# Squares of the residual stream summed on VectorE before one product with ones, and the modulation blocks behind it

## The chip, the cores and the metric

The kernel runs on one core of one Trainium2 chip. The metric is the device time of one execution in microseconds (us). TensorE, VectorE, ScalarE, GpSimd and SyncE are called PE, DVE, ACT, POOL and SP, as in the profile. All data are float32.

## The reference, cut to what matters

The network has four blocks over 512 tokens of width 1024: a sparse-attention and convolution layer and a latent-attention layer, each with a squared-relu MLP behind it, and then two layers (differential attention, neighbourhood attention) whose normed input is scaled and shifted by a modulation, over 512 tokens and, in the first, 256 context tokens beside them. Each of the four sublayers of the first part ends in a residual step, after which the next norm begins:

```
x = x + _rms_norm(mix, norm_mix_post[layer])        # post norm and residual
hn = _rms_norm(x, norm_ffn_pre[layer])              # pre norm of the next sublayer
# _rms_norm: x * rsqrt(mean(x * x over the 1024 features) + 1e-6) * gain
```

The modulation is independent of x: `silu(c) @ mod_w + mod_b` and the same of `c_ctx`, for two layers of 3072 columns. The kernel computes it as 48 blocks of 128 columns and spreads these over the four residual steps.

## The kernel before, in words

Features lie on the 128 partitions, tokens along the free dimension. The residual stream is `xT`, 8 tiles (`KT = 8`) of 128 features x 512 tokens, with the context's 256 tokens behind them (`TT = 768`). `hT` has the same shape and holds the normed input, or the output of a sublayer. Weights come through a ring of eight slabs of 512 KB, each with a semaphore for its arrival (`slab_in`) and one for its last use (`slab_done`); SP waits for the latter before it loads the slab anew, strictly in the order of the program.

A norm sums squares over partitions, so the sum is a product with a matrix of ones: ACT squares the tiles into `sqb` (in the tensor `arena`), PE adds up `ones @ sqb[k]` over k in one bank of PSUM, ACT takes the root (`act_std`, line 278), DVE the reciprocal (`dve_rs`, line 283), and DVE multiplies (`dve_scaled`, line 289). A matrix product in float32 shows two records on PE in the trace, so one 128x512 product with ones is two records of line 398, and one modulation block (8 products with 2 columns each) is 16 records of line 1187.

Each engine has its own list of instructions and works through it in order; semaphores join them. There is no planner: the order is that of the functions called in each engine's block at the end of `program`. Around a residual step r it is

* PE: the sublayer's last linear (`pe_linear`, its statistic's product at line 334), then `pe_residual`, then the next sublayer's products (line 326 for the MLP's first linear `up0` and `up1`, line 1030 for the latent attention, line 1349 for the differential attention).
* ACT: `act_mix` of the linear (squares at line 352, copy at 353), then `act_residual`: root of the post norm, the eight squares of `xT` as its tiles come (line 265), root of the pre norm.
* DVE: `dve_sumsq` (line 342: here the squares of the post norm are already added on DVE before one product with ones), then `dve_residual`: reciprocal, then for each tile the scaled output (line 409) and the addition to `xT` (line 414), one tile apart; then the pre norm's reciprocal and scaling, and `dve_mod_out`, which waits for the last modulation block and adds the bias (line 1197).
* SP: the loads of the modulation's slabs (`sp_mod`), then those of the next sublayer.

`MODS = [0, 11, 22, 33, 48]` (line 1158) says which of the 48 blocks belong to which of the four steps: 11, 11, 11 and 15. In `pe_residual` five of them stand ahead of the sum, one behind the second, fourth and sixth tile's product with ones, and the last three (in the fourth step seven) behind the eighth. In the fourth step (`res3`) the norm covers 768 tokens (`c = TT`), so each tile has a 512-column and a 256-column product; its scaling is not `dve_scaled` but `dve_modulated` (lines 1240 to 1249), which works over all tiles twice, and PE waits for all of it and for `md_b` (the modulation written out) before it goes on (lines 2042, 2043).

Of the kernel before, what the change touches and what calls it, by code (L numbers as in the profile page):

```python
# [16 lines left out]
ALU = mybir.AluOpType  # L17
# [4 lines left out]
S = 512  # L22
C = 256
TT = S + C
DM = 1024
KT = DM // P
# [71 lines left out]
def program(nc, d, out):  # L98
    ctx = ExitStack()
    with ctx:  # L100
        def sb(name, shape, dt=F32):
            return ctx.enter_context(nc.sbuf_tensor(name, shape, dt))

        def sem(name):
            return ctx.enter_context(nc.semaphore(name))
# [9 lines left out]
        rs = sb("rs", [P, TT])  # L115
# [4 lines left out]
        def bk(i):  # L120
            return bank[i // 2][:, i % 2, :]

        ident, ones, b64 = (cst[:, c:c + P] for c in (C_ID, C_ONE, C_B64))
# [5 lines left out]
        def part(a, n):  # L129
            return arena[:, a:a + n]  # L130
# [33 lines left out]
        def arrived(eng, phase, s, i):  # L164
            eng.wait_ge(slab_in[s], i * 16 + 16 * (before[phase][s] + 1))
# [73 lines left out]
        def dve_start(dve):  # L239
            for g in range(12):  # L240
                t, k = g // 2, 4 * (g % 2)
                dve.wait_ge(x_t, g + 1)
                dve.tensor_copy(xT[:, k:k + 4, P * t:P * t + P],
                                bk(g % 4).rearrange("p (j n) -> p j n", j=4)).then_inc(x_ev, 1)

        n_sq, n_sum, n_std, n_rs, n_out, r_x, n_acc = (
            sem("norm_" + x) for x in ("sq", "sum", "std", "rs", "out", "x", "acc"))

        class Norm:

# [5 lines left out]
        def spans(c):  # L258
            return [(0, S)] + ([(S, c)] if c > S else [])
# [21 lines left out]
        def dve_rs(dve, nm, c):  # L281
            dve.wait_ge(n_std, nm.i + 1)
            dve.reciprocal(rs[:, 0:c], rs[:, 0:c]).then_inc(n_rs, 1)
            dve.wait_ge(n_rs, nm.i + 1)

        def dve_scaled(dve, src, gain, dst, c):

            for k in range(KT):
                dve.scalar_tensor_tensor(out=dst[:, k, 0:c], in0=src[:, k, 0:c], scalar=gain[:, k:k + 1],
                                         in1=rs[:, 0:c], op0=ALU.mult, op1=ALU.mult).then_inc(n_out, 1)  # L290

        sqb = part(0, KT * TT).rearrange("p (k n) -> p k n", k=KT)
# [98 lines left out]
        def pe_residual(pe, r, c):  # L391

            first, last = MODS[r.i], MODS[r.i + 1]
            pe_mod(pe, r.i, first, first + 5)
            for k in range(KT):
                pe.wait_ge(n_sq, r.pre.k + k + 1)
                for j, (a, z) in enumerate(spans(c)):
                    m = pe.matmul(bk(6 + j)[:, 0:z - a], ones, sqb[:, k, a:z], start=k == 0, stop=k == KT - 1)
                if k == KT - 1:
                    m.then_inc(n_sum, 1)  # L400
                elif k % 2:
                    pe_mod(pe, r.i, first + 5 + k // 2, first + 6 + k // 2)
            pe_mod(pe, r.i, first + 8, last)

        def dve_residual(dve, r, g_post, g_pre, c):
            dve_rs(dve, r.post, S)
            for k in range(KT + 1):
                if k < KT:
                    dve.scalar_tensor_tensor(out=hT[:, k, 0:S], in0=hT[:, k, 0:S],
                                             scalar=gains[:, g_post, k:k + 1], in1=rs[:, 0:S],  # L410
                                             op0=ALU.mult, op1=ALU.mult).then_inc(n_out, 1)
                if k > 0:
                    dve.wait_ge(n_out, r.post.k + k)
                    dve.tensor_tensor(xT[:, k - 1, 0:S], xT[:, k - 1, 0:S], hT[:, k - 1, 0:S], ALU.add)\
                        .then_inc(r_x, 1)
            if g_pre is not None:
                dve_rs(dve, r.pre, c)
                dve_scaled(dve, xT, gains[:, g_pre, :], hT, c)
# [213 lines left out]
        def dve_topk(dve):  # L632

            n = [0]

            def link(ins, wait=True):
                n[0] += 1
                ins.then_inc(tk, 1)
                if wait:
                    dve.wait_ge(tk, n[0])  # L640
            dve.wait_ge(i_acc, 54)
            for t in (1, 2, 3):
                link(dve.tensor_tensor(WK[t], score[t], cz[:, 512 - P * (t + 1):512], ALU.add), t == 3)
            start = n[0]

            def body(i):
                dve.wait_ge(tk, i * 3 + start)
                apart(dve)
                for t in (1, 2, 3):
                    dve.max(best[:, t - 1, :], WK[t]).then_inc(am, 1)  # L650
                for t in (1, 2, 3):
                    dve.wait_ge(am, i * 3 + t)
                    apart(dve)
                    dve.match_replace(WK[t], best[:, t - 1, :], WK[t], TAKEN).then_inc(tk, 1)
            loop(dve, 0, TOPK // 8, body)
            n[0] = start + 3 * (TOPK // 8)
            dve.wait_ge(tk, n[0])
            for t in (1, 2, 3):
                dve.tensor_scalar(amask[t], WK[t], -2.0e38, NEG, ALU.is_gt, ALU.mult).then_inc(am, 1)
# [334 lines left out]
        def dve_att0(dve):  # L994
            dve.wait_ge(am, 51)
            run_pairs(att0, "dve", dve)
# [172 lines left out]
        def mod_slot(b, n):  # L1169

            i = n - MODS[b]
            return (f"mod{b}", i) if i < SLOTS else (f"mod{b}b", i - SLOTS)
# [6 lines left out]
        def pe_mod(pe, b, n0, n1):  # L1179

            if n0 == 0:
                pe.wait_ge(md_c, 3)
            for n in range(n0, n1):
                phase, s = mod_slot(b, n)
                arrived(pe, phase, s, 0)
                for k in range(KT):
                    mm = pe.matmul(bk(5)[:, 2 * n:2 * n + 2], ring[s][:, k, :], cc[:, k, :],
                                   start=k == 0, stop=k == KT - 1, skip_group_check=True)
                mm.then_inc(slab_done[s], 1)
# [706 lines left out]
        res0, res1, res2, res3 = res  # L1896
# [99 lines left out]
        @block.sync  # L1996
        def _(sp):
            sp_start(sp)
            sp_positions(sp, tab0)
            sp_index(sp)  # L2000
            sp_att0(sp)
            sp_linear(sp, wout0)
            sp_mod(sp, 0)
            sp_linear(sp, up0)
            sp_linear(sp, down0)
            sp_mod(sp, 1)
            sp_low(sp)
            sp.wait_ge(n_out, res1.pre.k)
            sp_positions(sp, tab1)
            sp_att1(sp)  # L2010
            sp_linear(sp, wout1)
            sp_mod(sp, 2)
            sp_linear(sp, up1)
            sp_linear(sp, down1)
            sp_mod(sp, 3)
            sp_dif(sp)
            sp_linear(sp, wout2)
            sp_nat(sp)
            sp_linear(sp, wout3)

            sp_out(sp)
# [61 lines left out]
        @block.vector  # L2083
        def _(dve):
            dve_start(dve)
            dve_tables(dve, tab0, 0)
            dve.wait_ge(small_in, SMALL)
            dve_rs(dve, pre0, S)
            dve_scaled(dve, xT, gains[:, 0, :], hT, S)
            dve_index(dve)  # L2090
            dve_topk(dve)
            dve_conv(dve)
            dve_att0(dve)
            dve_mod(dve)
            dve_sumsq(dve, wout0)
            dve_residual(dve, res0, 2, 4, S)
            dve_mod_out(dve, 0)
            dve_square(dve, up0)
            dve_sumsq(dve, down0)
            dve_residual(dve, res1, 6, 1, S)  # L2100
            dve_mod_out(dve, 1)
            dve_tables(dve, tab1, 1)
            dve_low(dve)
            run_pairs(att1, "dve", dve)
            dve_sumsq(dve, wout1)
            dve_residual(dve, res2, 3, 5, S)
            dve_mod_out(dve, 2)
            dve_gsc(dve, 0, 6)
            dve_square(dve, up1)
            dve_sumsq(dve, down1)  # L2110
            dve_residual(dve, res3, 7, None, S)
            dve_modulated(dve, res3.pre, 0, 0)
            dve_mod_out(dve, 3)
            dve_gsc(dve, 1, 10)
            dve.wait_ge(ds["ax"], 16)
            run_dif(dve_dif, dve)
            dve_gated(dve, gated2)
            dve_modulated(dve, pre9, 1, 16)
            dve_nat(dve)
            dve_gated(dve, gated3)  # L2120

            dve_out_all(dve)
# [35 lines left out]
```

## Time and profile before

| | |
|---|---|
| median of 3 runs | 4206.31 us (4205.41 to 4209.82) |
| the profiled execution | 4209.42 us |
| its span in the profile | 4207.8 us |
| mean granted clock of PE | 0.965 of full |
| PE busy | 3910.8 us, 93% |
| PE's weight loads busy | 2173.3 us, 52% |
| DVE busy | 1720.9 us, 41% |
| ACT busy | 1133.2 us, 27% |
| DMA | 245.84 MB, mean 58 GB/s |

Times inside the profile count from the start of the span. Busy time of PE includes matmuls whose ends are modelled, so a busy PE need not be at its peak. The column PEclk is the share of the full clock that was granted to PE in a stretch. Instructions of loops and helpers bear the line of the helper.

### The profile page before, as it was taken

The page shows a single profiled execution, that of the slowest core. Times are in us where ns is not written, and L with a number is a line of the kernel's source. Part 1 is how long each engine was busy: PE and PEld are TensorE (multiplying, and loading weights), DVE is VectorE, ACT ScalarE, POOL GpSimd, SP SyncE. Part 2 cuts the span into 40 slices and gives each one's busy share as a digit, 9 for nine tenths or more (in the row PEclk, how much of TensorE's full clock was granted, in tenths as well). Part 3 has the DMA queues.
Part 4 walks back from the last instruction along what each step waited for, and adds up shares of the span by engine and source line. Part 5 has one row for each costly group of instructions (what it writes and reads, how often), then busy time and mean ns, then how long its engine had stood idle before and what let it go on. Part 6 is the DMA issues. An engine that isn't in the chain of part 4 may idle for free. (4 is left out here: it accounts for less than half of the span.)

```text
span 4207.8 us, 40999 instructions
## 1 busy us (share of the span) xinstructions
PE 3910.8 (93%) x14714; PEld 2173.3 (52%) x14714; DVE 1720.9 (41%) x3022; ACT 1133.2 (27%) x2031; POOL 143.1 (3%) x227
## 2 busy tenths in 40 slices
PE   6998999998889999999999999999697999999989
PEld 2455544444445444466656565656354555555554
DVE  3743210003552000035666666666403555555540
ACT  1112100001331000012434343434200444554430
POOL 6500000000000000000000000000000000000000
PEclk8998899998998999989999999999899999999999
DMA  7521322222012322231101010101011112211111
GB/s 153 131 70 51 100 77 78 75 80 55 24 45 69 98 78 75 75 110 31 31 29 34 26 35 25 35 25 35 10 50 50 48 55 58 57 55 55 55 38 55
DMA packets 456402, 245.84 MB, mean 58 GB/s; under 512 B 44256, under 2 KB 448352, under 8 KB 456320
## 3 DMA queue, kind: packets, MB, share of 16 engines
q1 hardware_dynamic: 420384, 216.15, 18.0%
q0 software_dynamic: 14144, 28.36, 2.5%
q10 hardware_dynamic: 21792, 0.22, 0.4%
q8 instruction: 54, 0.88, 0.1%
q14 instruction: 28, 0.23, 0.0%
HBM read 229.83 MB, written 14.80 MB: 58 GB/s over the span
## 5 line engine op out<-in xcount | busy, mean ns | idle before, releaser
L326 PE MATMUL bank<-big,ring 128*128 128x512 f32 (+1 forms) x2048 | 829.3, 568 | 13.6 <-DVE big L1613 8.4
L873 PE MATMUL bank<-hT,ring 128*128 128x512 f32 (+1 forms) x1664 | 633.2, 530 | 23.3 <-DVE hT L1248 19.8
L326 PEld LDWEIGHTS bank<-big,ring 128*128 128x128 f32 x2048 | 390.2, 191 | 451.2 <-issue 427.9
L1349 PE MATMUL bank<-hT,ring 128*128 128x512 f32 (+1 forms) x1536 | 521.8, 491 | 21.0 <-DVE big L1601 16.3
L873 PEld LDWEIGHTS bank<-hT,ring 128*128 128x128 f32 x1664 | 310.6, 191 | 300.4 <-issue 269.1
L326 PE MATMUL bank<-hT,ring 128*128 128x512 f32 x1024 | 444.3, 597 | 0.0
L1349 PEld LDWEIGHTS bank<-hT,ring 128*128 128x128 f32 x1536 | 287.6, 190 | 250.8 <-issue 213.0
L326 PEld LDWEIGHTS bank<-hT,ring 128*128 128x128 f32 x1024 | 196.2, 192 | 246.6 <-issue 244.5
L778 ACT ACTIVATE arena<-bank 128x512 f32<-128x512 f32 (+2 forms) x224 | 118.3, 528 | 464.3 <-PE bank L771 464.2
L342 DVE TENSOR_TENSOR arena<-arena 128x512 f32<-128x512 f32 x28 | 19.4, 692 | 536.0 <-ACT arena L352 536.0
L375 DVE TENSOR_TENSOR big<-arena 128x512 f32 x64 | 44.3, 693 | 397.6 <-ACT arena L365 397.6
L1344 PE MATMUL bank<-ring,hT 128*128 128x128 f32 x1536 | 182.2, 277 | 15.5 <-DVE arena L1568 15.5
L1344 PEld LDWEIGHTS bank<-ring,hT 128*128 128x128 f32 x1536 | 179.1, 193 | 30.4 <-DVE arena L1568 17.1
L1574 DVE RECIPROCAL rs<-rs 128x768 f32<-128x768 f32 x32 | 158.5, 4953 | 68.7 <-ACT rs L1469 68.7
L746 DVE CUSTOM_DVE_ANT_0 arena<-bank,big 128x512 f32<-128x512 f32 (+2 forms) x152 | 101.3, 666 | 202.5 <-PE bank L726 202.5
L755 ACT ACTIVATE arena<-arena,cols 128x512 f32<-128x512 f32 (+2 forms) x224 | 145.5, 650 | 89.7 <-DVE cols L749 88.7
L1443 ACT ACTIVATE arena<-bank,cols 128x768 f32<-128x768 f32 x128 | 114.1, 896 | 173.8 <-DVE cols L1542 173.6
L352 ACT ACTIVATE arena<-bank 128x512 f32<-128x512 f32 (+1 forms) x32 | 19.1, 597 | 523.8 <-PE bank L326 523.8
L365 ACT ACTIVATE arena<-bank 128x512 f32<-128x512 f32 x64 | 38.2, 597 | 420.3 <-PE bank L326 420.3
L771 PE MATMUL bank<-cst,arena 128*128 128x128 f32 x752 | 129.4, 288 | 17.4 <-DVE arena L763 12.3
L726 PE MATMUL bank<-arena 64*128 64x256 f32 (+7 forms) x704 | 137.3, 439 | 6.9 <-issue 4.0
L1863 POOL DMA_DIRECT2D big<-bias_d x16 | 13.3, 831 | 3802.4 <-DVE big L1878 3048.7
(223 smaller groups left out, 4382.7 us busy)
## 6 DMA issues: line engine op xcount, KB each, us to landing
ring<-in_mlp_w SPq DMA_DIRECT2D x128, 512.0 KB, 3.8
ring<-in_a_w_in SPq DMA_DIRECT2D x64, 512.0 KB, 4.0
ring<-in_b_w_in SPq DMA_DIRECT2D x64, 512.0 KB, 4.1
ring<-in_mod_w SPq DMA_DIRECT2D x48, 512.0 KB, 3.7
ring<-in_even_w_in SPq DMA_DIRECT2D x32, 512.0 KB, 4.0
bias_d<-tb POOLq DMA_DIRECT2D x96, 128.0 KB, 3.5
big<-bias_d POOLq DMA_DIRECT2D x16, 768.0 KB, 5.4
ring<-in_a_w_out SPq DMA_DIRECT2D x16, 512.0 KB, 3.6
```

Of the source, the lines that this page charges most:

```text
L326: mm = pe.matmul(bk(m % 2 + 2 * j)[:, 0:z - a], ring[s][:, k, :], ln.rhs(g * KT + k, a, z), start=g == 0 and k == 0, stop=g == ln.kg - 1 a ...
L375: dve.tensor_tensor(at(big, n), relu[:, m % 2, :], relu[:, m % 2, :], ALU.mult)\
L726: m = pe.matmul(o_of(s, o, key), ph.query(e, s, t), key, start=n == 0, stop=last, skip_group_check=True)
L746: dve.tensor_tensor_reduce(sc[:, u % 2, 0:w], bk(u % 2)[:, 0:w], ph.mask(e, s, t), 1.0, -3.0e38, ALU.add, ALU.max, stat[:, 0, u:u + 1]).th ...
L755: act.activation(pr[:, u % 2, 0:w], sc[:, u % 2, 0:w], ACT.Exp, scale=ph.scale, bias=stat[:, 1, u:u + 1], accum_out=stat[:, 2, u:u + 1]).t ...
L771: m = pe.transpose(bk(4)[:, P * k:P * k + P], pr[:, u % 2, P * k:P * k + P], ident)
L778: act.activation(pt[:, u % 2, 0:w], bk(4)[:, 0:w], ACT.Copy).then_inc(p_pt, 1)
L873: mm = pe.matmul(bk(b + n)[0:m, 0:z - a], ring[s][:, k, 0:m], (rhs or hcol)(k, a, z), start=k == 0, stop=k == kt - 1)
L1344: mm = pe.matmul(flatb[2][:, P * t:P * t + P], hT[:, k, P * t:P * t + P], ring[s][:, k, :], start=k == 0, stop=k == KT - 1, skip_group_che ...
L1349: mm = pe.matmul(flatb[2][:, a:z], ring[s][:, k, :], hT[:, k, a:z], start=k == 0, stop=k == KT - 1)
L1443: mm = act.activation(d_p[s], flatb[s][:, 0:TT], ACT.Exp, bias=dst[:, 4 + s:5 + s], accum_out=dst[:, 8 + s:9 + s])
L1574: dve.reciprocal(rs[:, :], rs[:, :]).then_inc(ds["rr"], 1)
```

## The change

`pe_residual` no longer multiplies each squared tile with ones. DVE adds the eight squared tiles into the first (`summed`, seven additions per step, with a new semaphore `r_acc`): each addition follows three tiles behind the residual additions, from tile 1 on, and the last two come after the loop. PE runs the same five modulation blocks first, waits for all seven additions, does one product with ones (two in the fourth step, of 512 and 256 columns), and then all the remaining modulation blocks (six; ten in the fourth step). The fourth call of `dve_residual` now passes `TT`, so that the context's squares are added as well. Nothing else differs.

```diff
         def pe_residual(pe, r, c):
             first, last = MODS[r.i], MODS[r.i + 1]
             pe_mod(pe, r.i, first, first + 5)
-            for k in range(KT):
-                pe.wait_ge(n_sq, r.pre.k + k + 1)
-                for j, (a, z) in enumerate(spans(c)):
-                    m = pe.matmul(bk(6 + j)[:, 0:z - a], ones, sqb[:, k, a:z], start=k == 0, stop=k == KT - 1)
-                if k == KT - 1:
-                    m.then_inc(n_sum, 1)
-                elif k % 2:
-                    pe_mod(pe, r.i, first + 5 + k // 2, first + 6 + k // 2)
-            pe_mod(pe, r.i, first + 8, last)
+            pe.wait_ge(r_acc, (KT - 1) * (r.i + 1))
+            for j, (a, z) in enumerate(spans(c)):
+                m = pe.matmul(bk(6 + j)[:, 0:z - a], ones, sqb[:, 0, a:z], start=True, stop=True)
+            m.then_inc(n_sum, 1)
+            pe_mod(pe, r.i, first + 5, last)
 
         def dve_residual(dve, r, g_post, g_pre, c):
             dve_rs(dve, r.post, S)
+
+            def summed(k):
+
+                dve.wait_ge(n_sq, r.pre.k + k + 1)
+                if k > 1:
+                    dve.wait_ge(r_acc, (KT - 1) * r.i + k - 1)
+                dve.tensor_tensor(sqb[:, 0, 0:c], sqb[:, 0, 0:c], sqb[:, k, 0:c], ALU.add).then_inc(r_acc, 1)
             for k in range(KT + 1):
...
                     dve.tensor_tensor(xT[:, k - 1, 0:S], xT[:, k - 1, 0:S], hT[:, k - 1, 0:S], ALU.add)\
                         .then_inc(r_x, 1)
+                if k > 3:
+                    summed(k - 3)
+            summed(KT - 2)
+            summed(KT - 1)
             if g_pre is not None:
                 dve_rs(dve, r.pre, c)
                 dve_scaled(dve, xT, gains[:, g_pre, :], hT, c)
...
-            dve_residual(dve, res3, 7, None, S)
+            dve_residual(dve, res3, 7, None, TT)
```

## Rows read from the trace of the kernel before

**Rows 1.** The page, busy time of the engines, share of the span and instructions.
```profile
PE 3910.8 (93%) x14714; PEld 2173.3 (52%) x14714; DVE 1720.9 (41%) x3022; ACT 1133.2 (27%) x2031; POOL 143.1 (3%) x227
```

**Rows 2.** Timeline of PE, first residual step: start us, length us, instructions, idle before.
```profile
459.14 1.13 PE L334 MATMUL bank<-arena,cst 128*128 128x512 f32 x2 [1.41 <-DVE arena L342]
460.11 15.19 PE L1187 MATMUL bank<-cc,ring 128*128 128x2 f32 x80
475.16 3.76 PE L398 MATMUL bank<-arena,cst 128*128 128x512 f32 x4
...
480.66 1.96 PE L398 MATMUL bank<-arena,cst 128*128 128x512 f32 x4
...
489.47 7.13 PE L1187 MATMUL bank<-cc,ring 128*128 128x2 f32 x48
496.47 8.71 PE L326 MATMUL bank<-hT,ring 128*128 128x512 f32 x16
```

**Rows 3.** Stretches: us, busy us and instructions by engine, PEclk, DMA share, GB/s.
```profile
462.00:465.00 3.00, 3.00 (x17) 3.00 (x16) 2.96 (x2) 0.00 (x0) 0.00 (x0) 0.53 0.59 173
...
480.70:489.40 8.70, 8.70 (x45) 5.90 (x46) 0.00 (x0) 0.00 (x0) 0.00 (x0) 1.00 0.00 0
489.40:492.50 3.10, 3.10 (x29) 3.03 (x28) 2.11 (x1) 0.69 (x1) 0.00 (x0) 1.00 0.00 0
493.00:496.40 3.40, 3.40 (x17) 3.40 (x18) 3.36 (x5) 0.00 (x0) 0.00 (x0) 0.50 0.82 236
...
1364.50:1370.00 5.50, 5.50 (x8) 2.40 (x9) 2.60 (x8) 0.00 (x0) 0.00 (x0) 0.50 0.79 212
...
1844.70:1863.90 19.20, 18.23 (x86) 18.16 (x87) 17.38 (x37) 0.00 (x0) 0.00 (x0) 0.50 0.56 163
```

**Rows 4.** Timeline of DVE, first residual step.
```profile
464.41 1.42 DVE L409 SCALAR_TENSOR_TENSOR hT<-hT,gains,rs 128x512 f32<-128x512 f32 x2
...
468.27 0.69 DVE L414 TENSOR_TENSOR xT<-xT,hT 128x512 f32<-128x512 f32 x1
468.87 0.75 DVE L409 SCALAR_TENSOR_TENSOR hT<-hT,gains,rs 128x512 f32<-128x512 f32 x1
...
473.32 1.29 DVE L414 TENSOR_TENSOR xT<-xT,hT 128x512 f32<-128x512 f32 x2
...
493.78 5.39 DVE L289 SCALAR_TENSOR_TENSOR hT<-xT,gains,rs 128x512 f32<-128x512 f32 x8
```

**Rows 5.** Timeline of ACT, first residual step.
```profile
474.05 1.23 ACT L265 ACTIVATE arena<-xT 128x512 f32<-128x512 f32 x2 [0.64 <-DVE xT L414]
489.67 0.69 ACT L278 ACTIVATE rs<-bank,cst 128x512 f32<-128x512 f32 x1 [14.39 <-PE bank L398]
```

**Rows 6.** Line 283, the reciprocals of all norms: duration ns min/median/max.
```profile
L283 DVE RECIPROCAL rs<-rs x10: 3352/3353/4953, 51.2 to 3210.6; 128x512 f32<-128x512 f32 x8, 128x768 f32<-128x768 f32 x2
```

**Rows 7.** Timeline of PE, begin and end of the second, third and fourth step.
```profile
940.33 1.12 PE L334 MATMUL bank<-arena,cst 128*128 128x512 f32 x2 [1.51 <-DVE arena L342]
...
977.56 7.95 PE L1030 MATMUL bank<-hT,ring 128*128 128x512 f32 x14
...
1326.69 1.12 PE L334 MATMUL bank<-arena,cst 128*128 128x512 f32 x2 [1.41 <-DVE arena L342]
...
1364.50 36.07 PE L326 MATMUL bank<-hT,ring 128*128 128x512 f32 x77
...
1809.53 1.12 PE L334 MATMUL bank<-arena,cst 128*128 128x512 f32 x2 [1.51 <-DVE arena L342]
...
1863.91 12.81 PE L1349 MATMUL bank<-hT,ring 128*128 128x512 f32 x32 [0.98 <-issue]
```

**Rows 8.** Timeline of DVE, fourth residual step.
```profile
1847.79 8.56 DVE L1243 SCALAR_TENSOR_TENSOR hT<-xT,gsc,rs 128x512 f32<-128x512 f32 x16
1856.27 5.35 DVE L1248 TENSOR_SCALAR hT<-hT,mods 128x512 f32<-128x512 f32 x16
```

**Rows 9.** Groups by line and shape: an addition on DVE over 768 columns, busy us, mean ns.
```profile
L1606 DVE TENSOR_TENSOR big<-big,arena 128x768 f32 x14 | 13.3, 952 | 0.0
```

More of the change, by code:

```diff
@@ L244, in dve_start @@
                                 bk(g % 4).rearrange("p (j n) -> p j n", j=4)).then_inc(x_ev, 1)
-        n_sq, n_sum, n_std, n_rs, n_out, r_x, n_acc = (
-            sem("norm_" + x) for x in ("sq", "sum", "std", "rs", "out", "x", "acc"))
+        n_sq, n_sum, n_std, n_rs, n_out, r_x, n_acc, r_acc = (
+            sem("norm_" + x) for x in ("sq", "sum", "std", "rs", "out", "x", "acc", "racc"))
         class Norm:
```

## The prediction

> **What bounds the kernel now.** I read the page first: PE is busy 93% of the span [rows 1], DVE 41%. Whatever lengthens PE's own list therefore lengthens the kernel, unless PE waits anyway. The change touches four short places, so I read the timeline of each engine there. In the first step PE goes from the statistic's product (459.14) to the MLP's first product (496.47) with no idle time at all: five modulation blocks, then four tiles' worth of products and blocks in turn, then three blocks [rows 2]. ACT's root of the pre norm waits 14.39 us for line 398 [rows 5]; DVE's scaling (from 493.78) has its first tile ready at 494.5, while PE is in its own blocks until 496.4 [rows 2, 4]. So what ends last in this step is PE's list of modulation blocks, not the norm. The same holds in the other steps; in the fourth PE waits another 0.98 us after its last block, for the modulation to be written out [rows 7].
>
> Then the clock, by stretches [rows 3]. Once PE has only modulation blocks, the granted clock falls to half (1.2 GHz): 0.53 in 462:465, and later 1.00 in 489.4:492.5 but 0.50 in 493:496.4. With four 512-column records in front of each block it stays at 1.00 (2.4 GHz) from 480.7 to 489.4. A block is bound by its 16 weight loads: 29 records in 3.10 us at full clock, 0.107 us each, 1.71 us a block; 86 records in 18.16 us at half clock, 0.211 us each, 3.38 us a block. This is the point on which the prediction turns: the products that the change removes are what holds PE's clock up while it works through the blocks.
>
> **What the change removes and adds, first step.**
>
> DVE. A residual addition starts 0.60 us before the next instruction (468.27 to 468.87) and lasts 0.69; I cost each new addition at these numbers, same shape and type [rows 4]. Before, the last tile's residual addition starts at 473.32 + 0.60 = 473.92. Four new additions stand ahead of it now (behind iterations 4 to 7): 476.32, ending 477.01. Their squares are three tiles old, so their waits cost nothing. The next addition runs 476.92 to 477.61; the last two each wait for the one before. A dependent DVE instruction starts some 0.04 us after its source (I read that off ACT's 474.05 against the addition that ends at 473.32 + 0.69 = 474.01 [rows 4, 5]), so they end at 478.34 and 479.07. The last square (0.63 us from 477.05) is ready by 477.7 and doesn't bind. What is queued behind these waits on DVE is only the pre norm's reciprocal, which could not start earlier anyway.
>
> PE, wait. The five blocks still end at 475.2 [rows 2]. PE then stands for 3.9 us, until 479.12. This is the wait that the change adds; queued behind it are the product and all remaining blocks, and behind those the MLP. The product starts 479.12 - 459.14 = 19.98 us after line 334 did.
>
> PE, product. It comes at half clock, since blocks and a pause precede it. Four records at half clock took 3.76 us with the drain [rows 2], so two take some 1.8: until 480.9. At full clock it would be 0.9 (half of 1.96).
>
> PE, six blocks, to 501.2 if at half clock (6 x 3.38 = 20.3); to 491.2 if at full (6 x 1.71 = 10.3). Which? Speaking for half: the statistic's product at line 334 is the same two records, it came at full clock, and blocks behind it still brought 0.53 in 462:465 [rows 2, 3]. And when PE started dense 512-column work from half clock at 1364.50, the clock still read 0.50 up to 1370 [rows 3], so a product of 1.8 us is short beside what the next linear needed. Against: the four records from 475.16 were followed by full clock. The new product is half of that. I take half clock for all six.
>
> Sum of the step: 19.98 + 1.8 + 20.3 = 42.1 us from line 334 to the next sublayer, against 496.47 - 459.14 = 37.33: +4.8. In terms: 3.9 of pause, less 14 of 16 records of line 398 (some 3.76 + 3 x 1.74 = 9.0 before, 1.8 now: -7.2), plus the clock of the blocks (20.3 against 21.2 - 9.0 = 12.2: +8.1).
>
> What gets earlier: the root of the norm starts at about 481.2 instead of 489.67, the reciprocal takes 3.35 [rows 6], so the scaled tiles come from 486.0 and are finished by 490.7. Nobody waits for them, PE is in its blocks until 501.2. The 8.5 us gained in the norm are hidden.
>
> **The other steps.** Second and third have the same counts. Before they take 977.56 - 940.33 = 37.23 and 1364.50 - 1326.69 = 37.81 us [rows 7]; with 42.1: +4.9 and +4.3. In the fourth, line 334 starts at 1809.53, and DVE starts 5.27 us later as in the first (464.41 - 459.14), at 1814.80. An addition over 768 columns lasts 0.95 us [rows 9], so one in a row costs 0.86. The last residual addition starts 9.51 + 4 x 0.86 after 1814.80, at 1827.75; with 0.60, then 0.95 + 2 x 0.99, the additions end at 1831.28. The product is four records, two of them half as long: 2.7 us, to 1834.0. Ten blocks at half clock: 33.8, to 1867.8. The wait for the modulation, 0.98, stays: 1868.8 against 1863.91, +4.9. Its scaling (root 0.9, reciprocal 4.95, then 8.5 and 5.35 [rows 6, 8]) would be done by 1854.1, hidden again.
>
> **DMA.** The last three slabs of a step lie in slots 0 to 2, and SP loads the next sublayer in order, so its first slab is issued once the fourth of the six blocks is done. That is at 494.4 now, 6.8 us ahead of its use. I cost it at nothing: before, the same slab was issued two blocks at full and half clock ahead, about 5 us. If the load were late, PE would wait up to 2 us per step.
>
> **Sum.** 4.8 + 4.9 + 4.3 + 4.9 = 18.9 us. The profiled execution took 4209.42 us (span 4207.8), so 4228.3 on its terms; it lies 3.1 above the median of the three runs, and I take the sum to the median: 4206.3 + 18.9 = 4225.2.
>
> **Bounds.** An addition: 0.60 (no wait can make it cheaper) to 0.75 if a second wait costs time of its own, +1 us a step, +4 in all. The start of the next sublayer at half clock: 1364.50 shows 5.5 us of it; in the first step 16 records took 8.71 us, which at 0.43 and 0.85 each makes 3.2. Half of that is loss, 1.6 to 2.8 us per start, before and after; four starts could shift the total by up to 4.8 either way, by half of that more likely. A pause costs nothing beyond itself, as the clock is down already.
>
> **Rivals.**
>
> The clock rises for a while behind the product. For it: it did behind four records. Against it: line 334. After the last product before, full clock lasted through 489.4:492.5 and was gone at 493, some 3.3 us. In that time PE does 1.93 blocks instead of 0.98, worth 0.95 x 3.38 = 3.2 us a step. Total 18.9 - 12.9 = 6.0 us slower, 4212.3.
>
> The blocks run at full clock, and the change is faster. It would happen if being busy were enough to get the clock up, since PE's blocks have no gaps. Place: the six or ten blocks behind the product. Price: 1.67 us a block and 0.9 for the product, so in the first three steps 14.0 - 3 x 10.9 = -18.7; in the fourth the scaling becomes the last to end (1832.9 + 0.9 + 5.0 + 0.1 + 13.8 = 1852.7): -11.2. Total -29.9, 4176.4. It decides once more than some three of the six blocks run at full clock (3 x 1.67 = 5.0, against +4.8). Against it: 1844.7:1863.9 has PE busy 18.23 of 19.20 us with such blocks, 18.16 of weight loads, at 0.50 throughout [rows 3].
> The Trainium skill (TensorE: Matmul & The Clock Gate, "Why this matters for your kernels") advises to keep TensorE busy without a break so that it gets and keeps its full clock. Taken so, it would bring this rival about; the trace disagrees for work that is nearly all weight loads, and I go by the trace.
>
> The additions or waits are slower than costed, +4 us (4229): inside the forecast's range.
>
> **Chances.** Forecast 0.84 (own range 4217 to 4232), clock up for a while 0.11, full clock 0.05. This kernel's measurement can tell about 0.2%, 8.4 us, from no change; the rival at +6.0 lies within that, the forecast beyond. So slower 0.84, same 0.11, faster 0.05. The range reaches to the first rival: 4212 to 4232.
>
> **What would show it.** Right: PE idle some 4 us ahead of the single product (line 402 or so) in each step, released by DVE's addition; PEclk 0.50 from there to the next sublayer; six blocks in about 20 us; the root of the pre norm some 8 us earlier relative to line 334; 42 us from line 334 to the next sublayer (59 in the fourth, 54.4 before). Wrong: PEclk at 1.00 in the blocks behind the product, or PE waiting for DVE's scaling instead of ending its blocks, or a pause well away from 3.9 us.

## The result, and the profile after

The changed kernel takes 4228.48 us (median of 20 runs, 4220.6 to 4234.57), the kernel before in the same comparison 4209.98 us (20 runs, 4205.41 to 4229.8). The medians lie 18.5 us apart, the means 16.0; the ratio estimated over all these runs is 1.0035, 95% interval 1.0025 to 1.0046, which is 10.5 to 19.4 us on 4210. Slower, by 0.4%, as forecast. The profiled execution took 4227.99 us, its span is 4226.3, and the mean granted clock fell from 0.965 to 0.958.

The busy times of the page (before: [rows 1]) hardly differ. PE did 70 records fewer and was as busy as before:

```profile
PE 3910.1 (93%) x14644; PEld 2187.8 (52%) x14644; DVE 1740.8 (41%) x3050; ACT 1133.5 (27%) x2031; POOL 142.8 (3%) x227
```

The timeline of PE through the first residual step (start us, length us, line, instructions, idle before), where [rows 2] stood:

```profile
450.18 1.12 PE L334 MATMUL bank<-arena,cst 128*128 128x512 f32 x2 [1.41 <-DVE arena L342]
...
470.32 2.07 PE L397 MATMUL bank<-arena,cst 128*128 128x512 f32 x2 [4.26 <-DVE arena L409]
472.19 20.47 PE L1194 MATMUL bank<-cc,ring 128*128 128x2 f32 x96
492.52 20.06 PE L326 MATMUL bank<-hT,ring 128*128 128x512 f32 x40
```

Line 1194 is what line 1187 was, line 397 is the single product, line 409 DVE's new addition. There are the pause of 4.26 us, the product in 2.07 and six blocks in 20.3 us. Now the stretches (us, then busy us and instructions of PE, PEld, DVE, ACT, POOL, then PEclk, DMA share, GB/s), against [rows 3]:

```profile
454.00:466.00 12.00, 12.00 (x57) 11.97 (x57) 11.96 (x18) 3.78 (x6) 0.00 (x0) 0.50 0.46 131
466.00:470.30 4.30, 0.06 (x1) 0.00 (x0) 4.05 (x7) 1.26 (x2) 0.00 (x0) 0.50 0.00 0
472.20:492.50 20.30, 20.30 (x97) 20.30 (x96) 8.74 (x9) 0.69 (x1) 0.00 (x0) 0.50 0.17 48
```

From 454 on, 3.8 us into the step, PE's clock is at half to the step's end, where before it was full from 480.7 to 492.5. DVE and ACT did what the change wanted (before: [rows 4, 5]); first DVE, then ACT:

```profile
467.99 2.28 DVE L409 TENSOR_TENSOR arena<-arena 128x512 f32<-128x512 f32 x3
473.15 3.35 DVE L283 RECIPROCAL rs<-rs 128x512 f32<-128x512 f32 x1 [2.88 <-ACT rs L278]
476.54 5.39 DVE L289 SCALAR_TENSOR_TENSOR hT<-xT,gains,rs 128x512 f32<-128x512 f32 x8
...
472.43 0.69 ACT L278 ACTIVATE rs<-bank,cst 128x512 f32<-128x512 f32 x1 [3.69 <-PE bank L397]
```

The root starts 22.25 us after line 334; before, 489.67 - 459.14 = 30.53. The norm is 8.3 us earlier and its eight tiles are ready at 481.9; PE takes the first of them at 492.52.

The other steps are alike. Here the pause ahead of the product, and where the step ends, of the second, third and fourth (before: [rows 7]):

```profile
957.57 2.08 PE L397 MATMUL bank<-arena,cst 128*128 128x512 f32 x2 [5.04 <-DVE arena L409]
979.77 12.78 PE L1037 MATMUL bank<-hT,ring 128*128 128x512 f32 x26
...
1351.76 2.08 PE L397 MATMUL bank<-arena,cst 128*128 128x512 f32 x2 [3.52 <-DVE arena L409]
1373.97 11.51 PE L326 MATMUL bank<-hT,ring 128*128 128x512 f32 x21
...
1840.47 2.93 PE L397 MATMUL bank<-arena,cst 128*128 128x512 f32 x4 [6.54 <-DVE arena L409]
1878.30 7.20 PE L1356 MATMUL bank<-hT,ring 128*128 128x512 f32 x13 [0.98 <-issue]
```

From line 334 to the next sublayer's first product, in us, with the time in it at half clock, added up from the clock's own records in the trace:

| | before | at half | after | at half |
|---|---|---|---|---|
| up to the first step | 459.1 | 64.9 | 450.2 | 34.1 |
| first step | 37.3 | 20.7 | 42.3 | 39.0 |
| second step | 37.2 | 20.5 | 42.3 | 38.2 |
| third step | 37.8 | 21.7 | 42.3 | 39.8 |
| fourth step | 54.4 | 33.0 | 59.8 | 56.1 |
| the three stretches between steps | 1238.0 | 53.2 | 1241.3 | 57.1 |
| behind the fourth step | 2343.9 | 80.8 | 2348.0 | 88.4 |

The steps grew by 5.0, 5.1, 4.5 and 5.4, together 20.0 us. The first line is a part that the change doesn't touch: it was 8.9 us shorter in this execution, with 30.8 us fewer of it at half clock, and the lines between and behind gave 7.4 us back. So two profiles alone can't settle a difference of this size, and each comparison below is read in the four steps, beside the total.

### The profile page after: what moved, and what is told of

It is laid out like the page before. It is cut to its first block and busy times, and to the rows that moved or that the text cites. A ratio compares the mean times of both kernels' runs of the same rounds, so it can differ in the third digit from the quotient of the medians.

```text
span 4226.3 us, 40911 instructions
## 1 busy us (share of the span) xinstructions
PE 3910.1 (93%) x14644; PEld 2187.8 (52%) x14644; DVE 1740.8 (41%) x3050; ACT 1133.5 (27%) x2031; POOL 142.8 (3%) x227
## 5 line engine op out<-in xcount | busy, mean ns | idle before, releaser
L342 DVE TENSOR_TENSOR arena<-arena 128x512 f32<-128x512 f32 x28 | 19.4, 691 | 534.5 <-ACT arena L352 534.5
L1351 PEld LDWEIGHTS bank<-ring,hT 128*128 128x128 f32 x1536 | 179.3, 193 | 30.4 <-DVE arena L1575 17.1
L1194 PEld LDWEIGHTS bank<-cc,ring 128*128 128x128 f32 x768 | 156.1, 316 | 5.2 <-issue 5.0
L365 ACT ACTIVATE arena<-bank 128x512 f32<-128x512 f32 x64 | 38.2, 597 | 446.9 <-PE bank L326 446.9
L1194 PE MATMUL bank<-cc,ring 128*128 128x2 f32 x768 | 154.8, 339 | 0.0
```

Of the source, the lines that this page charges most:

```text
L1351: mm = pe.matmul(flatb[2][:, P * t:P * t + P], hT[:, k, P * t:P * t + P], ring[s][:, k, :], start=k == 0, stop=k == KT - 1, skip_group_che ...
```

## The experiments

### The additions without the rest

The kernel before, with `dve_residual` as in the change, but into a spare tile that nobody reads:

```diff
+                dve.tensor_tensor(spare[:, 0:c], sqb[:, 0, 0:c] if k == 1 else spare[:, 0:c], sqb[:, k, 0:c], ALU.add)
```

> The kernel before, with the seven additions per step put on VectorE in the places where the change has them, but into a spare tile that nobody reads; TensorE still multiplies every squared tile with ones. My theory (the additions cost nothing in themselves, VectorE has room): the four steps keep their 37.3, 37.2, 37.8 and 54.4 us, total 0 +-3 us against the kernel before, because the eighth squared tile is now ready 2.4 us later, at about 18.6 us after line 334, while TensorE asks for it only after some 28 us. Rival (VectorE's additions slow the residual tiles or ScalarE's squares by contention, and that is the loss): the steps get longer by 2 to 5 us each, +8 to +20 us.

Measured: 4210.58 us (12 runs), ratio to before 1.0004 (0.9988 to 1.0019); steps 37.3, 37.2, 37.8 and 54.4, the same as before. VectorE's 28 additions are hidden; the loss isn't theirs.

### Seven blocks ahead instead of five

```diff
-            pe_mod(pe, r.i, first, first + 5)
+            pe_mod(pe, r.i, first, first + 7)
...
-            pe_mod(pe, r.i, first + 5, last)
+            pe_mod(pe, r.i, first + 7, last)
```

> The changed kernel with seven instead of five modulation blocks ahead of the single product, so that TensorE has work while VectorE adds. My theory (TensorE's list sets the end, and its pauses of 4.3, 5.0, 3.5 and 6.5 us in the changed kernel are lost): two blocks at half clock last 6.8 us, so the pauses go to nothing, the norm ends some 3 us later and is still hidden; steps 38.1, 37.3, 38.8 and 53.3 us, -19 us against the changed kernel, so about the time of the kernel before. Rival (the norm's chain, or the clock alone, sets the end of a step): no gain or a loss, steps stay at 42.3 and 59.8.

Measured: 4212.26 us (12 runs), ratio to before 0.9997 (0.9983 to 1.0011); steps 38.2, 36.9, 38.7 and 53.1. PE in the first step, and two stretches of it (columns as above):

```profile
460.84 21.97 PE L1194 MATMUL bank<-cc,ring 128*128 128x2 f32 x112
482.67 2.05 PE L397 MATMUL bank<-arena,cst 128*128 128x512 f32 x2
484.51 13.65 PE L1194 MATMUL bank<-cc,ring 128*128 128x2 f32 x64
498.03 2.91 PE L326 MATMUL bank<-hT,ring 128*128 128x512 f32 x3
...
464.00:482.00 18.00, 18.00 (x86) 18.00 (x86) 15.71 (x24) 5.04 (x8) 0.00 (x0) 0.50 0.30 87
485.00:498.00 13.00, 13.00 (x62) 13.00 (x63) 8.74 (x9) 0.45 (x1) 0.00 (x0) 0.50 0.26 76
```

No idle time stands ahead of line 397 any more, in any step, and the loss is gone, though the blocks still run at half clock from 464 on. So the loss of the changed kernel is the pause: its four pauses add up to 19.4 us, its steps grew by 20.0. What the blocks lose by the clock and what 14 removed records save are nearly equal.

### The other seven products put back, two ahead of the first block

```diff
             m.then_inc(n_sum, 1)
-            pe_mod(pe, r.i, first + 5, last)
+            for k in range(1, KT):
+                for j, (a, z) in enumerate(spans(c)):
+                    pe.matmul(bk(2 + j)[:, 0:z - a], ones, sqb[:, k, a:z], start=k == 1, stop=k == KT - 1)
+                if k % 2 and k < KT - 1:
+                    pe_mod(pe, r.i, first + 5 + k // 2, first + 6 + k // 2)
+            pe_mod(pe, r.i, first + 8, last)
```

> The changed kernel, and behind its single product the other seven products with ones per step put back between the blocks, in the order of before, into banks that nobody reads. My theory (the removed products had held up the granted clock of the blocks between them, and so had cost almost nothing): the blocks behind the product are granted full clock for about as long as before, each costs 1.71 instead of 3.4 us, the products cost 0.87 (first ones 1.7) each, and a step takes 42 us +-1.5, as without them: total within 5 us of the changed kernel although TensorE has 56 more products of 512 columns (and 7 of 256). Rival (the clock has nothing to do with it): blocks unchanged and the products on top, +6 to +8 us a step, +26 to +32 us.

Measured: 4251.62 us (6 runs, 4221.45 to 4257.45), 23 above the changed kernel: the total misses my range and comes near the rival's. The steps tell why: 54.3, 41.5, 54.3 and 61.5. The second is what I expected. The first has everything at half clock, blocks and products, as with the rival, but it is 11.9 us longer than in the changed kernel, where the rival had 6 to 8: at half clock its seven products take some 1.8 us each. The instructions of the two steps are the same. First step, then second:

```profile
477.14 2.08 PE L397 MATMUL bank<-arena,cst 128*128 128x512 f32 x2 [5.31 <-DVE arena L414]
479.01 1.92 PE L401 MATMUL bank<-arena,cst 128*128 128x512 f32 x2
480.71 3.41 PE L1199 MATMUL bank<-cc,ring 128*128 128x2 f32 x16
483.99 3.76 PE L401 MATMUL bank<-arena,cst 128*128 128x512 f32 x4
487.54 3.41 PE L1199 MATMUL bank<-cc,ring 128*128 128x2 f32 x16
...
977.94 1.91 PE L401 MATMUL bank<-arena,cst 128*128 128x512 f32 x2
979.65 2.17 PE L1199 MATMUL bank<-cc,ring 128*128 128x2 f32 x16
981.68 1.96 PE L401 MATMUL bank<-arena,cst 128*128 128x512 f32 x4
983.48 1.84 PE L1199 MATMUL bank<-cc,ring 128*128 128x2 f32 x16
```

In the first step the alternation of products (3.76) and blocks (3.41) stays at half clock to its end; in the second the clock rises during the first block, and the same alternation (1.96 and 1.84) keeps it. The stretch 484:501 of the first step reads PEclk 0.50:

```profile
484.00:501.00 17.00, 17.00 (x45) 11.00 (x46) 4.75 (x8) 0.00 (x0) 0.00 (x0) 0.50 0.00 0
```

Neither theory had this. The same instructions do not fix the clock here: in each of these steps the alternation kept the level that it had when it began or that it reached in its first block. Behind two tiles' products the rise came in the second and fourth step and not in the first and third; what decides it is not shown.

### Four products in a row, in the kernel before

If so, the kernel before, too, may run the alternation of a step at half clock in some of its executions. In each comparison it has a group of runs of 4223.8 to 4229.8 us (4 of 20, 5 of 23, 7 of 18, 4 of 13) above all its others, of which the highest is 4215.5; in the last three comparisons their granted clock is 0.961 to 0.963, that of the others 0.965 to 0.967. Here the same instructions stand in another order: four tiles' products, a block, two tiles, a block, two tiles, four blocks.

```diff
-                elif k % 2:
-                    pe_mod(pe, r.i, first + 5 + k // 2, first + 6 + k // 2)
-            pe_mod(pe, r.i, first + 8, last)
+                elif k in (3, 5):
+                    pe_mod(pe, r.i, first + 5 + (k - 3) // 2, first + 6 + (k - 3) // 2)
+            pe_mod(pe, r.i, first + 7, last)
```

> The kernel before, with one move in TensorE's list: behind the five blocks come the products of four squared tiles in a row (eight records of 512 columns, before: four), then a block, two tiles, a block, two tiles, and four blocks. Same instructions in all. My theory after the run with the products put back (there the alternation of products and blocks stayed at half clock through two whole steps and at full clock in one, so either clock keeps itself up, and the rise behind the first row of products is a matter of chance in a step): four tiles in a row make the rise sure, the steps keep 36.5 to 39 us, and the runs of about 4225 us that the kernel before has in some of its executions go away; median 4205 to 4214, spread under 8 us. Rival (the slow executions of before come from elsewhere): about one run in five is still 15 to 20 us above the others.

Measured: 4209.08 us (4201.31 to 4211.14), ratio 0.9983 (0.9968 to 0.9997), steps 36.0, 36.0, 37.7 and 54.3. None of its 12 runs was above 4211.2, while 7 of the 18 of the kernel before beside it were at 4225 or more. The upper group is gone, which agrees with the theory, though the spread is 9.8 us where I expected under 8, and two steps lie 0.5 us below my range. No trace shows the kernel before in an execution of its upper group, so that a step at half clock makes it longer is inferred; the stretch ahead of the first step, which differs by 10 us between the traces here, may have a part in it.

### Four products in a row, in the changed kernel

The run with the products put back, with the same rule for its blocks (`k in (3, 5)`, then `first + 7`).

> The changed kernel with the other seven products with ones put back behind its single product, as in the run at 4251 us, but with four products in a row (eight records) ahead of the first block instead of two; then a block, two products, a block, two products, four blocks. My theory (clock at half: two products in a row lift it only if they fall luckily, four in a row lift it always; once lifted, the alternation holds it): all four steps look as the second step of that run or better, 40 to 43 us (54.3 in its first and third step), the fourth 57 to 62; total 4215 to 4232 us, no longer than the changed kernel although it has the removed products again. Rival (the alternation of products and blocks stays at half clock whatever precedes it, when it begins after a pause): steps of 54 us, 4245 to 4260 us.

Measured: 4234.53 us (10 runs; four at 4222 to 4229, six at 4233 to 4238.5), ratio to before 1.0049 (1.0031 to 1.0066). In the profiled execution (4221.98) the first three steps take 41.5, 41.5 and 41.4 us as I expected, and the fourth 64.8, longer than my 57 to 62. PE in the first step:

```profile
471.03 2.08 PE L397 MATMUL bank<-arena,cst 128*128 128x512 f32 x2 [4.25 <-DVE arena L414]
472.90 3.63 PE L401 MATMUL bank<-arena,cst 128*128 128x512 f32 x6
476.36 1.84 PE L1199 MATMUL bank<-cc,ring 128*128 128x2 f32 x16
...
483.37 9.13 PE L1199 MATMUL bank<-cc,ring 128*128 128x2 f32 x64
```

Against the run with two in a row the two steps of 54 us are gone, and a step with 14 more records lasts 41.5 us where the changed kernel's lasts 42.3: in the first three steps of this execution the products that the change removed paid for themselves through the clock. In the fourth they did not: it is 5.0 us longer than the changed kernel's. "Always" is not shown: the median is 2.5 us above my range and 6 above the changed kernel's, and the runs still lie mostly around 4222 and around 4237 us, of which only the lower group has a trace.

### The blocks with exchanged operands

Now `cc` is the weight (2 columns) and the slab streams past it (128 columns); the rows that come out are copied by ScalarE and turned back by small transposes:

```diff
-                    mm = pe.matmul(bk(5)[:, 2 * n:2 * n + 2], ring[s][:, k, :], cc[:, k, :],
+                    mm = pe.matmul(row_at(b, n), cc[:, k, :], ring[s][:, k, :],
...
+            for n in range(n0, n1):
+                mm = pe.transpose(bk(5)[:, 2 * n:2 * n + 2], mrow[0:2, P * (n - n0):P * (n - n0) + P], ident[0:2, 0:2])
```

The first kernel with it keeps everything of the change, with eleven blocks ahead of the product (in the fourth step the last four stand behind it).

> The changed kernel with the operands of the modulation's products exchanged: the two columns of cc are loaded as weights and the slab's 128 columns stream past them, so a block is 16 records with 128 moving columns and leaves two rows of 128 numbers; ScalarE copies the rows out, and 11 (15) small transposes turn them back into columns. Eleven blocks stand ahead of the single product. My theory (the blocks are slow because, being nearly all weight loads, they bring the clock to half): PEclk stays at 1.00 in the blocks, a block takes 1.7 to 1.8 us, eleven end about when the additions do, and the step is bounded by the norm's chain: 26 to 28 us in three steps, 43 to 46 in the fourth, -55 to -65 us against the changed kernel, about 4165 to 4175 us. Rival (the clock falls in the blocks whatever streams in them, or a block's 16 products cost as much either way): eleven blocks ahead take 34 us or more, the step 42 us or longer, no gain.

Measured: 4153.26 us (4152.89 to 4153.81, 4 runs), ratio to before 0.986 (0.9837 to 0.9883): faster than both kernels, and beyond my range on the good side. The steps are 26.5, 26.5, 26.5 and 44.2, as expected. PE in the first step, and two stretches of it:

```profile
451.75 19.38 PE L1206 MATMUL bank<-ring,cc 128*2 128x128 f32 x176
471.06 1.13 PE L398 MATMUL bank<-arena,cst 128*128 128x512 f32 x2
474.28 1.24 PE L1222 MATMUL bank<-cst,arena 2*128 2x2 f32 x11 [2.09 <-ACT arena L1216]
477.23 5.24 PE L326 MATMUL bank<-hT,ring 128*128 128x512 f32 x7 [1.71 <-DVE hT L289]
```

```profile
455.00:460.00 5.00, 5.00 (x48) 3.89 (x47) 4.96 (x8) 1.26 (x2) 0.00 (x0) 1.00 0.87 245
465.00:470.50 5.50, 5.50 (x53) 4.29 (x51) 5.29 (x9) 1.89 (x3) 0.00 (x0) 1.00 0.23 65
```

PEclk is 1.00 through eleven blocks; a block takes 19.38 / 11 = 1.76 us. PE now idles twice, the second time for DVE's scaled tile: the norm's chain bounds the step, and here the earlier norm is worth something. At full clock a record of a weight load lasts 0.085 us with 2 columns, where it lasted 0.192 with 128; duration in ns, min/median/max, here in 455:470 and in the kernel before in 489.4:492.5:

```profile
L1206 PEld LDWEIGHTS bank<-ring,cc x139: 85/85/85, 454.9 to 470.0; 128*2 128x2 f32 x139
L1187 PEld LDWEIGHTS bank<-cc,ring x28: 190/192/192, 489.5 to 492.5; 128*128 128x128 f32 x28
```

The Trainium skill (TensorE: Matmul & The Clock Gate, "LDWEIGHTS (loading the stationary operand)") has the load's time go with its columns. By direction the trace agrees, but not in proportion: 64 times fewer columns make the record 2.3 times shorter, and the measurement decides. The exchange changes two things at once, fewer columns to load and more to stream; which of them keeps the clock up is not separated by any run here.

The steps explain 43.0 of the 56.5 us between the medians. In the profile 8.4 more lie in the stretch up to the first step (450.7 against 459.1 us), which this edit doesn't touch and which was as short in the changed kernel's profile; the rest is 2.5 us between the second and third step and 1.7 elsewhere. I would promise some 45 us of it.

The same exchange in the changed kernel's own order (five ahead), and in the kernel before (no additions on VectorE). First the changed kernel's order:

> The changed kernel with exchanged operands in the blocks as in the run with eleven ahead (4153 us), but in the changed kernel's own order: five blocks, the wait for the additions, the product, six (ten) blocks, the transposes. It parts the gain of the exchange from that of the order. My theory: the five blocks end 9 us after line 334, TensorE pauses some 10 us, the clock falls in the pause, the product takes 1.9 us, one or two blocks come at half clock and the rest at full; a step is 35 to 38 us (42.3 in the changed kernel, 26.5 with eleven ahead), the fourth 46 to 51; total 4180 to 4200 us. Rival (the exchange alone brings nearly all, the order little): under 4165 us.

Measured: 4190.99 us (5 runs), ratio 0.9933 (0.9907 to 0.9959), within my range; steps 34.8, 35.2, 36.2 and 45.6, the first and the last 0.2 and 0.4 us below it.

```profile
461.23 8.89 PE L1206 MATMUL bank<-ring,cc 128*2 128x128 f32 x80
480.31 2.08 PE L398 MATMUL bank<-arena,cst 128*128 128x512 f32 x2 [10.19 <-DVE arena L411]
482.32 11.28 PE L1206 MATMUL bank<-ring,cc 128*2 128x128 f32 x96
...
480.40:482.30 1.90, 1.90 (x2) 0.42 (x2) 0.00 (x0) 0.00 (x0) 0.00 (x0) 0.50 0.04 9
482.40:484.50 2.10, 2.10 (x15) 1.38 (x15) 1.35 (x1) 1.15 (x2) 0.00 (x0) 0.70 0.00 0
484.50:486.00 1.50, 1.50 (x16) 1.17 (x14) 1.50 (x1) 0.00 (x0) 0.00 (x0) 1.00 0.00 0
```

The pause of 10.19 us costs its length and half clock in the product and in part of the first block behind it; then the clock is full again. For the whole gain exchange and order are both needed.

> The kernel before, with exchanged operands in the blocks and nothing of the change: TensorE multiplies every squared tile with ones. It tells whether the additions on VectorE are worth anything once the blocks no longer cost clock. My theory: all blocks at full clock, the sum ends 21 to 22 us after line 334, then three blocks and the transposes behind the norm; steps 28 to 30 us (26.5 with the additions on VectorE and eleven blocks ahead), the fourth about 45; total 4160 to 4172 us, slower than 4153 by the products that VectorE's additions save. Rival (the products with ones cost nothing here either): 4150 to 4157 us.

Measured: 4182.67 us (4 runs, 4174.28 to 4183.08), ratio 0.9923 (0.9894 to 0.9952); steps 29.8, 29.8, 29.8 and 47.2. The three are as expected, the fourth is 2.2 us longer; my total was too low, since 30.1 us less in the steps is 4180 from 4210. With full clock the additions on VectorE together with the order are worth 3.3 us a step in the first three and 3.0 in the fourth (against 26.5 and 44.2), 12.8 of the 29.4 us between the two medians; the rest lies outside the steps.

### The sum shared between VectorE and TensorE

The fastest kernel, but VectorE adds only tiles 1 to 3, and PE has seven blocks, the products of tiles 0 and 4, a block, those of tiles 5 to 7, and the rest.

> The kernel at 4153 us (exchanged operands, eleven blocks ahead of the product), with the sum shared: VectorE adds only tiles 1 to 3 into tile 0, TensorE multiplies this and tiles 4 to 7 with ones, with seven blocks ahead and one between. My theory (the step is now bounded by the chain from the post norm over VectorE's residual to the pre norm, so fewer additions shorten it by up to 2.4 us, until TensorE's own list of some 25.5 us is the bound): 25.5 to 26.2 us in three steps (26.5 before), 41 to 43 in the fourth (44.2), total 4143 to 4150 us. Rival (the additions are hidden, no gain): 4152 to 4155 us.

Measured: 4170.18 us (4 runs, 4166.96 to 4179.97), ratio 0.9901 (0.9868 to 0.9933), slower than 4153 against my forecast, and than its rival's 4152 to 4155. Steps 28.7, 28.7, 30.4 and 45.8:

```profile
458.77 12.39 PE L1209 MATMUL bank<-ring,cc 128*2 128x128 f32 x112
473.19 1.98 PE L401 MATMUL bank<-arena,cst 128*128 128x512 f32 x4 [2.03 <-DVE arena L416]
...
479.72 5.40 PE L1209 MATMUL bank<-ring,cc 128*2 128x128 f32 x48
```

I had costed PE's list without its wait: the third addition comes only in the seventh iteration of VectorE's loop, so PE pauses 2.03 us with three blocks still to do, and those then stand behind the product. The steps are 9.8 us longer in all than in the run at 4153 us; the other 7 us between the medians lie outside the steps.

## Why the prediction was right, and what it missed

**The sum.** Predicted +18.9 us, measured +18.5 between medians (16.0 between means, and 10.5 to 19.4 by the interval of the ratio) and +20.0 in the four steps of the traces. The mechanism carries the 20.0. That the medians come within 0.4 us of the forecast is partly luck: between the two profiles, stretches that the forecast put at nothing changed by -8.9 and +7.4 us. The absolute 4225.2 is 3.3 low, which is nearly the 3.7 by which the kernel before, over 20 runs, lies above the three runs that I started from.

**PE's list sets the end.** Right. The seven-ahead run removes the pause and the loss with it.

**The pause.** Mechanism right, size a little off: 3.9 us predicted in the first step, measured 4.26, and 5.04, 3.52 and 6.54 in the others. The additions ended 20.09 us after line 334 started, 0.16 later than I said; the steps' five blocks end earlier or later with the moment at which the clock falls.

**The product** at half clock: 1.8 predicted, 2.07 to 2.08 measured, up to its end; the blocks start 1.87 us after it does.

**The six blocks at half clock:** 20.3 predicted, 20.3 measured, PEclk 0.50 throughout; the ten of the fourth step 33.8 predicted, 34.1 measured. A step: 42.1 predicted, 42.3 measured, three times; the fourth 59.3 and 59.8.

**The norm is early and hidden:** right, 8.5 us predicted, 8.3 measured. **The additions cost nothing in themselves:** right, 1.0004 (0.9988 to 1.0019).

**Terms of the split.** I put the loss as +3.9 of pause, -7.2 of products and +8.1 of clock. Seven ahead shows the last two together near zero: steps of 38.2, 36.9 and 38.7 against 37.3, 37.2 and 37.8.

**Rivals.** The one in which the clock rises behind the product did not occur in the profiled steps. The one in which continuous work is enough for full clock is refuted for these blocks: PE was busy 20.30 of 20.30 us at 0.50. With exchanged operands the clock did come back in continuous work, in the run at 4191 us, and stayed full through eleven blocks in the run at 4153. So what I took there from the Trainium skill (TensorE: Matmul & The Clock Gate, "Why this matters for your kernels") is borne out by the exchanged blocks, and neither by the blocks as they were nor by the first step of the run at 4251 us, where products and blocks in turn kept PE busy 17.00 of 17.00 us at 0.50.

**What I missed.** I took the kernel before as a fixed 37 us a step. That its clock rises behind its first four records only in most executions is what the runs with the products put back and with four in a row point to; it would account for the group some 15 us above the rest, but no trace shows it. The changed kernel has no such alternation and yet spreads over 14.0 us; where these arise is open. I had put the unpredictable part at under 5 us.

## What to carry to other kernels

Before removing products from TensorE, see in the profile what clock they hold up for their neighbours. Here blocks that are nearly all weight loads came down to half clock (3.38 us a block instead of 1.71), and the dense products between them cost nothing on balance. Better than either was here to turn the operands so that the wide one streams (1.76 us a block), together with an order in which TensorE has no pause ahead of the product in three of the four steps. And a wait for another engine's sum belongs behind enough of the engine's own work, costed with the iteration in which that sum really comes.

## What was not expected of the hardware

The same alternation of products and blocks ran at half clock for 24 us in one step (3.76 and 3.41 us) and at full clock in the next (1.96 and 1.84), in one execution. In both steps the level, once there, lasted as long as the alternation did.

The stretch ahead of the first step, which no edit touched, took 450.2 to 460.5 us in the eleven traces here, with 34.1 to 68.3 us of it at half clock; the more of it, the longer the stretch. Most of the difference between the two profiles lies in one place, in attention products with pauses between them: half clock from 373.4 to 404.1 before, only from 378.4 to 385.2 after.
